# Second layer: normalisation and sine products kept in PSUM, every fourth q and gate slice split on VectorE

## The edit

In normalisation, the residual sum stays in the PSUM banks of the product, and is subtracted and scaled there; the last step writes it to SBUF. The sine products of the rotary step go to free PSUM banks. The keys' copy is a second addition in its place. The factor 0.5 of the gate moves to the scale of the values' copy, and gate and reciprocal sum are applied together with the heads, one head at a time. Slices Q1_AT+1, +5, +9 and +13 are split on VectorE. Banks are waited for until `N` in place of `Y`. The scheduler's costs are changed.

```diff
-ON_POOL = set(range(KV_AT, OUT_AT[1] + 4))
+ON_POOL = set(range(KV_AT, OUT_AT[1] + 4)) - set(range(Q1_AT + 1, OUT_AT[1], 4))
...
-            add("pe", "kv", ("KV", t, j), 1.5, ..., j == 0 and (("dve", "Y", 0, 0) if t else ("dve", "Y", 1, 1)))
+            add("pe", "kv", ("KV", t, j), 1.5, ..., j == 0 and (("dve", "N", 0, 0) if t else ("dve", "N", 1, 1)))
...
-        add("dve", "rope", ("kr", t, 0), 1.4, ("pe", "KV", t, 1))
+        add("dve", "rope", ("kr", t, 0), 1.3, ("pe", "KV", t, 1))
-        add("dve", "rope", ("qr", b, 0), 2.4, ("pe", "QP", b, 3))
+        add("dve", "rope", ("qr", b, 0), 2.25, ("pe", "QP", b, 3))
-            add("dve", "att", ("am", i, 0), 1.5, ...)      # AS 1.5 -> 1.0, exp 1.45 -> 1.05, AT 0.55 -> 0.5, PV 0.95 -> 0.9,
+            add("dve", "att", ("am", i, 0), 1.35, ...)     # q1, z1, o1 1.38 -> 1.44, gd 0.6 -> 0.2, og 0.42 -> 0.6
...
                 if j == 0:
-                    pe.wait_ge(S["l_yev"], 1 if t else 4)
+                    pe.wait_ge(S["l_ln"], 1 if t else 4)
...
                     if b == 0:
-                        pe.wait_ge(S["l_yev"], 2 + a)
+                        pe.wait_ge(S["l_ln"], 2 + a)
...
-                act.activation(vs[:, t, :], ps[:, KV_BANKS[t], P:2 * P], ACT.Copy).then_inc(S["v_s"], 1)
+                act.activation(vs[:, t, :], ps[:, KV_BANKS[t], P:2 * P], ACT.Copy, scale=0.5).then_inc(S["v_s"], 1)
...
-                dve.scalar_tensor_tensor(y[:, cut], x_old[:, cut], ALPHA, ps[:, banks[half], :], ALU.mult, ALU.add)\
-                   .then_inc(S["l_yev"], 1)
+                y = ps[:, banks[half], :]
+                dve.scalar_tensor_tensor(y, x_old[:, cut], ALPHA, y, ALU.mult, ALU.add).then_inc(S["l_yev"], 1)
...
-                own.next(dve.bn_stats(stats[:, half, :], y[:, cut]))
+                own.next(dve.bn_stats(stats[:, half, :], y))
...
-                dve.scalar_tensor_tensor(y[:, cut], y[:, cut], mv[:, nth, 3:4], shift[:, cut], ALU.mult, ALU.add)\
+                dve.scalar_tensor_tensor(y[:, cut], ps[:, banks[half], :], mv[:, nth, 3:4], shift[:, cut], ALU.mult, ALU.add)\
...
-                own.next(rotary(k_rot[:, t, :, 0, :], ps[:, KV_BANKS[t], 0:P]..., k_turned[:, t, :, :], ...))
-                own.wait()
-                dve.tensor_copy(k_rot[:, t, :, 1, :], k_rot[:, t, :, 0, :]).then_inc(S["k_rot"], 1)
+                half, turned = (ps[:, KV_BANKS[t], at:at + P].rearrange("p (c d) -> p c d", c=KVH) for at in (0, 2 * P))
+                rotary(k_rot[:, t, :, 0, :], half, turned, ...)
+                dve.tensor_tensor(k_rot[:, t, :, 1, :], k_rot[:, t, :, 0, :], turned, ALU.add)
+                dve.tensor_tensor(k_rot[:, t, :, 0, :], k_rot[:, t, :, 0, :], turned, ALU.add).then_inc(S["k_rot"], 1)
...
+                turned = ps[:, QT_BANKS[b], :].rearrange("p (h d) -> p h d", h=8)
...
+                dve.tensor_tensor(q_rot[:, heads, :], q_rot[:, heads, :], turned, ALU.add).then_inc(S["q_rot"], 1)
...
-                own.next(dve.reciprocal(den[:, heads], den[:, heads]))
-                own.wait()
-                dve.wait_ge(S["z_g"], r // 2 + 1)
-                dve.scalar_tensor_tensor(part, part, 0.5, den[:, heads].unsqueeze(2).broadcast_to([P, 4, HD]), ALU.mult, ALU.mult)\
-                   .then_inc(S["a_gd"], 1)
+                dve.reciprocal(den[:, heads], den[:, heads]).then_inc(S["a_gd"], 1)
...
-                dve.tensor_tensor(og1[:, 256 * r:256 * (r + 1)], ps[:, O_BANKS[r % 2], 0:256], z1[:, r // 2, half], ALU.mult)\
+                for i in range(4):
+                    h, cut = 4 * r + i, slice(HD * i, HD * (i + 1))
+                    gated = dve.scalar_tensor_tensor(og1[:, HD * h:HD * (h + 1)], ps[:, O_BANKS[r % 2], cut], den[:, h:h + 1],
+                                                     z1[:, r // 2, ...], ALU.mult, ALU.mult)
...
-                    y, gain = NORMS[a][0], NORMS[a][3]
+                    banks, gain = NORMS[a][2], NORMS[a][3]
+                    y = ps[:, banks[0]:banks[1] + 1, :].rearrange("p a n -> p (a n)")
                     own.next(dve.scalar_tensor_tensor(y, y, mv[:, a, 0:1], gain, ALU.subtract, ALU.mult))
```

More of the change, by code:

```diff
@@ L345, in turned @@
         for j in range(2):
-            add("pe", "kv", ("KV", t, j), 1.5, ("dve", "xl", nth, j), low_at(KV_AT + j, 1), j == 0 and (("dve", "Y", 0, 0) if t else ("dve", "Y", 1, 1)))
+            add("pe", "kv", ("KV", t, j), 1.5, ("dve", "xl", nth, j), low_at(KV_AT + j, 1), j == 0 and (("dve", "N", 0, 0) if t else ("dve", "N", 1, 1)))
     normal(0)
@@ L353, in steps_of_layers @@
         for j in range(4):
-            add("pe", "q1", ("QP", a, j), 1.38, ("dve", "xl", 0, j // 2), low_at(Q1_AT + 4 * a + j, 1),
-                j == 0 and (("dve", "Y", 1, 0) if a else ("dve", "Y", 0, 1)))
-            add("pe", "z1", ("ZP", a, j), 1.38, ("dve", "xl", 0, j // 2), low_at(Z1_AT + 4 * a + j, 1), j == 0 and ("dve", "xl", 1, a))
+            add("pe", "q1", ("QP", a, j), 1.44, ("dve", "xl", 0, j // 2), low_at(Q1_AT + 4 * a + j, 1),
+                j == 0 and (("dve", "N", 1, 0) if a else ("dve", "N", 0, 1)))
+            add("pe", "z1", ("ZP", a, j), 1.44, ("dve", "xl", 0, j // 2), low_at(Z1_AT + 4 * a + j, 1), j == 0 and ("dve", "xl", 1, a))
     for t, b in ((1, 0), (0, 1)):
-        add("dve", "rope", ("kr", t, 0), 1.4, ("pe", "KV", t, 1))
+        add("dve", "rope", ("kr", t, 0), 1.3, ("pe", "KV", t, 1))
         add("act", "vs", ("vs", t, 0), 0.3, ("dve", "kr", t, 0))
-        add("dve", "rope", ("qr", b, 0), 2.4, ("pe", "QP", b, 3))
+        add("dve", "rope", ("qr", b, 0), 2.25, ("pe", "QP", b, 3))
         add("pe", "qt", ("QT", b, 0), 0.45, ("dve", "qr", b, 0), ("dve", "xl", 0, b))
@@ L369, in steps_of_layers @@
     for r in range(4):
-        add("pe", "att", ("AS", r, 0), 1.5, ("dve", "ql", r // 2, 0), ("dve", "kl", 0, 0), ("dve", "qr", 0, 0),
+        add("pe", "att", ("AS", r, 0), 1.0, ("dve", "ql", r // 2, 0), ("dve", "kl", 0, 0), ("dve", "qr", 0, 0),
             r and ("dve", "am", 2 * r - 1, 0))
         for i in (2 * r, 2 * r + 1):
-            add("dve", "att", ("am", i, 0), 1.5, ("pe", "AS", r, 0), ("dve", "sinks", 0, 0))
-            add("act", "exp", ("ex", i, 0), 1.45, ("dve", "am", i, 0))
-            add("pe", "probs", ("AT", i, 0), 0.55, ("act", "ex", i, 0), ("dve", "ql", i % 2, 0), i > 1 and ("dve", "ac", i - 2, 0), i > 3 and ("pe", "PV", i - 4, 0))
+            add("dve", "att", ("am", i, 0), 1.35, ("pe", "AS", r, 0), ("dve", "sinks", 0, 0))
+            add("act", "exp", ("ex", i, 0), 1.05, ("dve", "am", i, 0))
+            add("pe", "probs", ("AT", i, 0), 0.5, ("act", "ex", i, 0), ("dve", "ql", i % 2, 0), i > 1 and ("dve", "ac", i - 2, 0), i > 3 and ("pe", "PV", i - 4, 0))
             add("dve", "probs", ("ac", i, 0), 0.7, ("pe", "AT", i, 0))
-            add("pe", "pv", ("PV", i, 0), 0.95, ("dve", "ac", i, 0), ("act", "vs", 0, 0), r and ("dve", "qr", 1, 0), r > 1 and ("dve", "gl", r - 2, 0))
-        add("dve", "gates", ("gd", r, 0), 0.6, ("act", "ex", 2 * r + 1, 0), ("dve", "zg", r // 2, 0))
-        add("dve", "gt", ("og", r, 0), 0.42, ("pe", "PV", 2 * r + 1, 0), ("dve", "gd", r, 0))
+            add("pe", "pv", ("PV", i, 0), 0.9, ("dve", "ac", i, 0), ("act", "vs", 0, 0), r and ("dve", "qr", 1, 0), r > 1 and ("dve", "gl", r - 2, 0))
+        add("dve", "gates", ("gd", r, 0), 0.2, ("act", "ex", 2 * r + 1, 0))
+        add("dve", "gt", ("og", r, 0), 0.6, ("pe", "PV", 2 * r + 1, 0), ("dve", "gd", r, 0), ("dve", "zg", r // 2, 0))
         add("pe", "gt", ("GT", r, 0), 0.25, ("dve", "og", r, 0))
@@ L386, in steps_of_layers @@
     for k in range(NK):
-        add("pe", "o1", ("OP", k, 0), 1.38, ("dve", "gl", k // 2, 0), low_at(OUT_AT[1] + k, 1), ("dve", "zg", 0, 0), ("dve", "zg", 1, 0))
+        add("pe", "o1", ("OP", k, 0), 1.44, ("dve", "gl", k // 2, 0), low_at(OUT_AT[1] + k, 1), ("dve", "zg", 0, 0), ("dve", "zg", 1, 0))
     normal(2)
@@ L575, in hybrid_trunk @@
             w_lo.append(over(f"w_lo{i}", [P, DM], lo, F32R))
-        q_turned = over("q_turned", [P, SH, HD], at["kT0"])
         q_rot = over("q_rot", [P, SH, HD], at["kT1"])
@@ L580, in hybrid_trunk @@
         vs = over("vs", [P, WT, P], at["v_tok1"])
-        k_turned = over("k_turned", [P, WT, KVH, HD], at["v_tok1"] + DM)
         k_rot = over("k_rot", [P, WT, KVH, 2, HD], at["v_tok1"] + 2 * DM)
@@ L1733, in residual @@
             def residual(nth, half):
-                y, x_old, banks = NORMS[nth][:3]
+                x_old, banks = NORMS[nth][1:3]
                 cut = slice(HALF * half, HALF * (half + 1))
@@ L1753, in shifted @@
             def shifted(nth, half):
-                y, shift = NORMS[nth][0], NORMS[nth][4]
+                y, banks, shift = NORMS[nth][0], NORMS[nth][2], NORMS[nth][4]
                 cut = slice(HALF * half, HALF * (half + 1))
@@ L1776, in rotary @@
                 own.wait()
-                return dve.tensor_tensor(dst, dst, turned, ALU.add)
             def turned_keys(t):
@@ L1781, in turned_keys @@
```

(35 more changed lines are left out.)

## What the kernel has to compute

```python
DEPTH = 2      # mixer 0: gated DeltaNet, mixer 1: sliding-window attention
...
def _swa_sinks(x, w_in, sinks, w_out, pos):
    ...
    q, k, v, z = jnp.split(x @ w_in, ...)          # w_in 1024 x 2304
    q = _rope(q.reshape(bsz, t_len, H, HD), pos)   # 16 heads of 64
    k = _rope(k.reshape(bsz, t_len, KVH, HD), pos) # 2 heads of 64
    ...                                            # own 128 tokens and the 128 before
    s = jnp.einsum("bnqhgd,bnkhd->bnhgqk", qb, kb).astype(f32) * HD ** -0.5
    s = jnp.where(valid[None, :, None, None], s, -jnp.inf)
    p = jax.nn.softmax(jnp.concatenate([s, sink], axis=-1), axis=-1)[..., :-1]
    o = jnp.einsum("bnhgqk,bnkhd->bnqhgd", p, vb).reshape(bsz, t_len, SWA_Q)
    return (o * jax.nn.silu(z)) @ w_out
...
x = _layernorm(DEEPNORM_ALPHA * x + y, ln_g[i], ln_b[i])
```

## The kernel as it stood

| what | value |
|---|---|
| median of 3 runs | 488.26 us (487.12 to 489.81) |
| the profiled execution's own time, and its span | 488.77 us, 487.0 us |
| TensorE busy over the span | 449.3 us (92%) |
| VectorE busy | 370.5 us (76%) |
| GpSimd busy | 180.4 us (37%) |
| TensorE busy from 405 to 450 us, of 45 us | 36.4 us |
| TensorE busy from 450 to 478 us, of 28 us | 28.0 us |
| TensorE's gaps from 416.3 to 446 us that the timeline lists | 0.15, 0.95, 0.70, 0.39, 0.49, 1.08, 0.31 us |
| VectorE busy from 415 to 450 us, of 35 us | 30.6 us |
| splits of a 128x512 half slice from 395 us on, VectorE and GpSimd | 13 of 684 ns, 44 of 1390 ns |
| keys' rotary sum 128x128, and copy of it | 790 ns, 1200 ns, two each |
| gate over sum, 128x256 | four of 932 ns |

### Profiler output for the unedited kernel

One profiled execution on the slowest core, in us unless ns is written; L12 is line 12 of the kernel. 1 busy time (PEld: TensorE's weight loads), 2 busy tenths in 40 slices (PEclk: granted clock), 3 DMA queues, 4 the chain that ended last, 5 costly groups with the idle time before them and its releaser, 6 DMA issues.

```text
span 487.0 us, 11157 instructions; the slowest of 8 cores (480.6 to 487.0 us)
## 1 busy us (share of the span) xinstructions
PE 449.3 (92%) x4225; PEld 370.9 (76%) x4225; DVE 370.5 (76%) x775; ACT 260.1 (53%) x711; POOL 180.4 (37%) x331
## 2 busy tenths in 40 slices
PE   1999999999999999999999999999797988788993
PEld 0578888778878788888888888898585866677882
DVE  2667799786887787878878887788586565879796
ACT  2665676454546455645663664455443253466762
POOL 5001158281532531540460730800000036987860
PEclk9999999999999999999999999999898799999998
DMA  7722244423442333115224433127446649545551
GB/s 215 252 71 96 90 145 135 119 59 80 93 110 64 101 68 97 40 40 151 68 64 122 90 109 77 49 53 225 139 133 215 125 112 219 181 137 173 171 175 44
DMA packets 57126, 57.33 MB, mean 118 GB/s; under 512 B 38064, under 2 KB 40688, under 8 KB 57072
## 3 DMA queue, kind: packets, MB, share of 16 engines
q1 hardware_dynamic: 48240, 31.90, 26.1%
q10 hardware_dynamic: 8832, 24.71, 15.8%
HBM read 52.76 MB, written 2.79 MB: 114 GB/s over the span
## 4 chain that ended last, share of the span: by engine, by line
PE 80%; DVE 9%; DMA 5%; ACT 3%; issue 2%; SPq 0%; DVEq 0%; ACTq 0%
PE ps L978 39%; PE ps L992 5%; PE ps L1141 3%; PE ps L1155 3%; PE ps L1050 3%; PE ps L1127 3%; PE ps L1181 3%; DMA w_raw<-in_wb 3%; DMA v_tok<-in_xt 2%; PE ps L1308 2%; PE ps L1226 2%; PE ps L1034 2%; PE ps L962 2%; PE ps L1288 1%; PE ps L1042 1%
## 5 line engine op out<-in xcount | busy, mean ns | idle before, releaser
L978 PE MATMUL ps<-act_hi,w_lo 128*128 128x512 f32 (+1 forms) x320 | 123.4, 386 | 0.0
L978 PE MATMUL ps<-act_lo,w_hi 128*128 128x512 f32 (+1 forms) x320 | 123.3, 385 | 0.0
L978 PE MATMUL ps<-act_hi,w_hi 128*128 128x512 f32 (+1 forms) x320 | 123.1, 385 | 0.0
L1613 DVE SCALAR_TENSOR_TENSOR conv<-xs,convw,conv 128x512 f32<-128x512 f32 (+1 forms) x120 | 84.6, 705 | 20.3 <-ACT xs L1407 18.0
L690 ACT ACTIVATE w_hi<-w_raw 128x512 fp32r<-128x512 f32 x132 | 75.6, 623 | 15.8 <-DMA w_raw<-in_wb 7.2
L978 PEld LDWEIGHTS ps<-act_lo,w_hi 128*128 128x128 f32 x320 | 60.5, 189 | 7.5
L978 PEld LDWEIGHTS ps<-act_hi,w_hi 128*128 128x128 f32 x320 | 60.6, 189 | 7.4 <-issue 0.3
L978 PEld LDWEIGHTS ps<-act_hi,w_lo 128*128 128x128 f32 x320 | 60.4, 189 | 7.6
L699 POOL TENSOR_TENSOR w_lo<-w_raw,w_hi 128x512 fp32r<-128x512 f32 x44 | 59.6, 1390 | 14.9 <-ACT w_hi L690 14.9
L922 POOL TENSOR_TENSOR rank<-inverse,blocks 128x24 f32<-128x24 f32 (+10 forms) x120 | 43.8, 365 | 54.4 <-DMA inverse<-blank 43.3
L699 DVE TENSOR_TENSOR w_lo<-w_raw,w_hi 128x512 fp32r<-128x512 f32 x88 | 59.5, 702 | 2.5 <-ACT w_hi L690 2.3
(11 more groups left out here) (252 smaller groups left out, 952.6 us busy)
## 6 DMA issues: line engine op xcount, KB each, us to landing
w_raw<-in_w_tiles ACTq DMA_DIRECT2D x24, 512.0 KB, 3.6
w_raw<-in_wb SPq DMA_DIRECT2D x18, 512.0 KB, 4.8
blocks<-blocks_in SPq DMA_DIRECT2D x32, 128.0 KB, 2.9
w_raw<-in_wa ACTq DMA_DIRECT2D x8, 512.0 KB, 4.7
w_raw<-in_a_w_out ACTq DMA_DIRECT2D x8, 512.0 KB, 4.3
w_raw<-in_b_w_out SPq DMA_DIRECT2D x8, 512.0 KB, 4.3
decay<-gc_rows ACTq DMA_DIRECT2D x7, 512.0 KB, 3.9
k_dec<-in_xt SPq DMA_DIRECT2D x4, 512.0 KB, 7.7
```

Of the source, the lines that this page charges most:

```text
L978: mm = pe.matmul(ps[:, g % 2, 0:WIDTH[g]], lhs[:, k * P:(k + 1) * P], rhs[:, k, cols], start=(i == 0), stop=(i == GROUP - 1))
L1613: ins = dve.scalar_tensor_tensor(conv[b][:, :], xs[b][:, first:first + wide], convw[:, k, tile:tile + 1], conv[b][:, :], ALU.mult, ALU.add)
```

## A guess before measuring

TensorE was taken as the limit in the second layer, without gaps from 446 us to its last product at 478 us. Winning two thirds of 4.07 us of earlier gaps gave 488.3 - 2.8 = 485.5 us, range 483.0 to 488.6.

## On the chip

The kernel now needs 1.2% more time.

The kernel became slower: 494.9 us median (493.8 to 495.98, 4 runs) against 489.01 us (487.12 to 489.81, 4 runs). The ratio is 1.0117, 95% interval 1.0093 to 1.0141.

The account below looks back on a forecast made before the run.

Parts of the forecast that it names:

- VectorE's steps beside GpSimd get short with an operand in PSUM: Second layer: 1024-wide subtraction from 1807 ns to about 1.35 us, shift from 1416 and q-half sum from 1667 to 0.7 us.
- The last normalisation kept its time: Last normalisation: it runs without GpSimd beside it, so its time was expected to stay.
- roughly 12 us: VectorE: time the change saves there, against 8 x 0.68 us added by the moved splits.
- two thirds of TensorE's 4.07 us of gaps are won, 2.8 us: Second layer: seven TensorE gaps after the 3.35 us one, most ended by VectorE steps; 2.8 us of 4.07 us won.
- freeing GpSimd of 8 half splits brings weights sooner: Moved weight splits: they free 8 x 1.39 us of GpSimd, so weights come sooner.
- a moved split adds 0.68 us per half: Moved weight splits: they add 8 x 0.68 us on VectorE, less than the roughly 12 us saved.
- The strongest way to be slower: VectorE: a split awaiting its late slice delays normalisation, some 4 us TensorE idle, partly offset; 491 us; slower by over 0.5%: 0.11.
- the later release of the PSUM banks costs nothing: Bank release: no cost, as the split x1 that these products need comes after the same step.
- the 3.35 us gap ahead of the keys and values isn't shortened: TensorE gap at 416 us: follows a late weight transfer and ScalarE steps queued behind it; the change doesn't shorten it.

Follow-up runs that it names:

- PSUM part alone: Kernel before with only normalisation, sine products, keys' second copy and gate steps changed; all splits on GpSimd, old costs and order: 486.95 us, ratio 0.995.

## Afterwards

### Why the prediction was wrong

The forecast was 485.5 us, faster; it took 494.9 us. The main cause is the line that moves four weight splits to VectorE: alone on the kernel before it made it 496.97 us against 488.87 us. It does so in two ways, by the place of the splits and by the order that the scheduler then plans. The steps from 489.0 to 494.9 us, as differences of medians, are: PSUM part alone -2.0 us (487.0 us), the new order of the engines +4.5 us (491.5 us with the splits still on GpSimd), the splits late on VectorE +3.4 us. The moved splits, with the order that follows from them, cost 8.1 us on the old steps and 7.9 us on the PSUM steps (there together with the scheduler's new costs), so the two parts of the change hardly touch each other.

- **That VectorE's steps beside GpSimd get short with an operand in PSUM: right.** Forecast 1.35, 0.7 and 0.7 us, measured 1.28, 0.75 and 0.69 us. The last normalisation kept its time as forecast (1274 and 1282 ns for its 1024-wide subtraction). VectorE's busy time fell by 9.5 us with the PSUM part alone (370.3 to 360.8 us, medians of the cores), where the forecast had roughly 12 us. The Trainium skill, "SBUF — State Buffer", section "Who interferes with whom", says that a VectorE instruction with two SBUF inputs contends with a GpSimd instruction that reads SBUF, and one with at most one SBUF input, outside the 2-port modes, doesn't. The trace agrees: 1807 ns became 1282 ns with GpSimd busy beside it.
- **That two thirds of TensorE's 4.07 us of gaps are won, 2.8 us: right in kind for the PSUM steps, too large.** (Two thirds are 2.7 us.) With the PSUM part alone the gaps fell by 3.7 us, but TensorE's work took 1.2 us more, at a lower granted clock, and the kernel won 2.0 us. On the one core whose clock stayed full, the stretch from the first keys' and values' product to TensorE's last product shrank by 4.9 us (62.6 to 57.7 us).
- **That freeing GpSimd of 8 half splits brings weights sooner: wrong, and the step that failed (3.4 us).** It counted the busy time of two engines and not when the split would come. A split does two things: it makes the low half, and it frees the raw buffer for the slice four places on. VectorE's list had it behind both normalisations: ready at 406.1 us, begun at 424.9 us. That stopped one transfer and, in order behind it, three more; SyncE, which issues them, waited 18.3 us, the DMA share was 0.02 and 0.00 from 415 to 425 us, and GpSimd idled 12.0 us. With a raw buffer of its own for the one slice that was held, and all splits on VectorE and as late as in after, the kernel took 491.35 us; with the splits back on GpSimd, 491.5 us; with three of them earlier on VectorE, 491.69 us. Three different ways of not holding the buffer give back nearly the same, 3.2 to 3.6 us.
- **That a moved split adds 0.68 us per half: mis-sized, and of little weight.** The eight moved halves took 1.09 us each in the mean on the slowest core, and up to 1.8 us beside GpSimd; a split too has two SBUF inputs. With the transfer freed the kernel was as fast as with the splits on GpSimd, though TensorE's stretch was still about 1 us longer (65.1 against 64.0 us).
- **Left out of the sum, and so put at nothing: the order, the larger part of the loss.** The scheduler plans anew from the set of slices that are split on GpSimd. With the first moved split late, it puts three q products behind the second tile's keys and values. The wait for that tile's input halves then has nothing to fill it (1.02 us), and the turned q comes later. That the set alone brings this order of TensorE's q and key products is the scheduler's own output; that the order costs 4.5 us is the difference of two kernels alike in all else, 486.95 and 491.5 us.
- **The strongest way to be slower, a VectorE stopped by a moved split that waits for its slice (491 us): the wrong way round.** In after VectorE had no idle time of over 0.15 us ahead of any of the eight moved halves, on any core; the slice waited for VectorE.
- **That the later release of the PSUM banks costs nothing: right as far as seen.** It is part of the kernel with the PSUM steps alone, whose gaps are 0.31 us in all.
- **That the 3.35 us gap ahead of the keys and values isn't shortened: right, but it was not neutral.** The first product there starts when a late transfer and ScalarE allow, so a quicker normalisation ahead of it only lengthens the gap: 2.3 us before, 3.4 us after, in the mean of the cores. The granted clock was then 0.50 (1.2 GHz) for all or part of the 24 products behind it on 7 of 8 cores, and they took 4.4 to 5.3 us there in place of 2.95 us (before: 5.25 us on one core only). With the gap filled by 12 products of no use they took 2.9 us on 7 of 8 cores, but the kernel with after's order and the splits on GpSimd went only from 491.5 to 490.24 us: TensorE's work shrank by 1.6 us, and its gaps grew by 1.2 us, waits for the normalisation among them.

The lower clock does not explain the 4.5 us of the order. In the stretch from the first of those 24 products to the last output product, the gaps grew by 2.7 us and the work by 1.3 us in the median of the cores. On cores that kept the full clock throughout, it took 57.7 us in before's order (PSUM part alone, one core) and 62.4 to 63.6 us in after's (splits on GpSimd and the gap filled, six cores). Which list costs it was not tested: those of TensorE, ScalarE and VectorE differ, those of GpSimd and SyncE are the same.

### What to carry to other kernels

A step that frees a buffer has a deadline set by the transfer behind it, not by who reads its result. Before moving it to an engine with idle time, ask at what moment that engine's list reaches it, what the buffer feeds next, and what stands behind that transfer in the same queue. Where a scheduler plans from the assignment, read the new order before the new durations: here the order cost more (4.5 us) than the late splits (3.4 us). And time won ahead of a wait that something else ends can lower TensorE's clock behind it.

### What the hardware showed that I had not expected

The clock didn't go by the length of the last gap alone. In before it stayed at full speed (2.4 GHz) behind a gap of 3.35 us on one core and was at half behind one of 2.36 us on another. In after it was at half for part of the 24 products behind gaps of 1.88 and 2.32 us. With the PSUM part alone the keys' products of core 1 began at full speed behind a gap of 2.04 us and slowed in the middle of their burst, from a start every 0.12 us to one every 0.21 us (timeline of TensorE):

```profile
416.36 0.28 PE L1208 MATMUL ps<-w_hi,x_hi 128*128 128x256 f32 x1
416.48 0.31 PE L1208 MATMUL ps<-w_hi,x_lo 128*128 128x256 f32 x1
416.60 0.40 PE L1208 MATMUL ps<-w_lo,x_hi 128*128 128x256 f32 x1
416.80 0.41 PE L1208 MATMUL ps<-w_hi,x_hi 128*128 128x256 f32 x1
417.01 0.41 PE L1208 MATMUL ps<-w_hi,x_lo 128*128 128x256 f32 x1
```

So a shorter gap alone did not keep the clock, and what decides it was not found out.
